# Two transformer layers written out in one block, with six expert weight slots and token tiles that pass one by one into the next layer

### What is the reference?

```python
def mixer_block(x, attn_norm, w_in, b_gate, ...):
    h = rmsnorm(x, attn_norm)
    proj = h @ w_in
    qa, ka, va, cq, ckv, kpe, glog = jnp.split(proj, cuts, axis=-1)
    ...
    ya = sliding_window_attention(qa, ka, va, a_sinks, rel_table) @ w_oa
    ...
    yb = causal_block_attention(qb, kb, vb) @ w_ob
    gates = jax.nn.sigmoid(glog + b_gate)
    ga, gb = gates[..., :D_MODEL], gates[..., D_MODEL:]
    return (ga * ya + gb * yb) @ w_o

def hier_moe(h, w_rg, b_rg, w_re, b_re, w_gate, w_up, w_down):
    # softmax over 4 groups, the best group; in it the best 2 of 8 experts
    ...
    def expert_block(args):
        xb, e = args
        return (jax.nn.silu(xb @ w_gate[e]) * (xb @ w_up[e])) @ w_down[e]
    ...

def reference(x, ...):                      # x: 1 x 512 x 1024, float32
    for l in range(DEPTH):                  # 2 layers
        x = x + mixer_block(x, attn_norm[l], w_in[l], ...)
        x = x + hier_moe(rmsnorm(x, ffn_norm[l]), ..., w_exp_gate[l], w_exp_up[l], w_exp_down[l])
    return x
```

### What does the change do?

The layer loop and the loops over experts are written out, all in one block, and the barrier between the layers is gone. The semaphores of a layer are cleared by GpSimd between the layers, ahead of the increment of `moe_done` for which every engine waits. Expert weights have six slots instead of four; the first ones are loaded from the end of the output projections of the two attention branches on, the sixth after the router's matmuls. The next layer's c1, c0 and c2 weights are issued under the last experts. At the layer's start every token tile passes by itself through combine, square, reciprocal root, norm (now on ScalarE), transpose and split, and TensorE has its projection passes between the transposes. The first block is merged in: c1 is issued ahead of the bias inputs, and the bias rows are stored after the load of g0. Gather and scatter take their index column straight, without a copy. The descriptor scratch is set to 2048 bytes of a partition.

```diff
-UNROLL = 4
-TURNS = EXP // UNROLL
-EXTRA = UNROLL
+BUFS = 4
+WSLOTS = 6
 PAD = 4096
 FIRST = 0
-XPER = EXP + 1
-CREDIT = UNROLL
+CREDIT = 4
...
-        wo_hi = [at("w_o_hi0", [P, KD, 512], F32R, 32 * K), at("w_o_hi1", [P, KD, 512], F32R, 0)]
+        wo_hi = [at("w_o_hi0", [P, KD, 512], F32R, 32 * K), at("w_o_hi1", [P, KD, 512], F32R, 170 * K)]
...
+        GU_AT, DN_AT = (0, 48, 32, 16, 80, 112), (204, 212, 64, 72, 188, 136)
+        gu_w = [at(f"expert_gate_up{s_}", [P, 2, 4 * T], F32, o_ * K) for s_, o_ in enumerate(GU_AT)]
+        dn_w = [at(f"expert_down{s_}", [P, 2, D], F32, o_ * K) for s_, o_ in enumerate(DN_AT)]
+        LOADS = [len(range(s_, EXP, WSLOTS)) for s_ in range(WSLOTS)]
...
-                sp.dma_start(pre_hot[:, :], hot).then_inc(pre_dma, 16)
-                sp.dma_start(pre_rel[0:BUCKETS, :], rel_bias).then_inc(pre_dma, 16)
-                sp.dma_start(cst[:, :], consts).then_inc(pre_dma, 16)
-                sp.dma_start(X[:, :, :], x[0].rearrange("(t p) d -> p t d", p=P)).then_inc(x_ld, 16)
-                load_first(sp, FIRST)
-                sp.wait_ge(pre_v, 5)
-
-                sp.dma_start(bias_dram, pre_bias[:, :].unsqueeze(1).broadcast_to([AH, P, BIAS_W])).then_inc(bias_st, 16)
...
-        with nc.Fori(0, L) as l:
-            with nc.Block() as block:
...
+                def load_c0(l):
+                    sp.dma_start(k_view(0, 512), w_in_cols(l, 0, 512)).then_inc(c_ld[0], 16)
+
+                def load_c1(l):
+                    sp.dma_start(k_view(1, 512), w_in_cols(l, 512, 512)).then_inc(c_ld[1], 16)
+
+                def load_c2(l):
+                    sp.dma_start(k_view(2, 160), w_in_cols(l, 1024, 160)).then_inc(c_ld[2], 16)
+                    sp.dma_start(k_view(2, BH * QK, 1280, 2), w_qb[l].rearrange("(k p) n -> p k n", p=P)).then_inc(c_ld[2], 16)
+                    sp.dma_start(slot(2, 1024, 2816), w_kvb[l]).then_inc(c_ld[2], 16)
+
+                def load_y(tt):
+                    yv = y_dram.rearrange("(t p k h) c -> t p k (h c)", p=P, k=2, h=2)
+                    sp.dma_start(yld[tt][:, :, :], yv[tt]).then_inc(yl[tt], 16)
+
+                sp.dma_start(cst[:, :], consts).then_inc(cst_ld, 16)
+                for tt in range(TT):
+                    sp.dma_start(X[:, tt, :], x[0, tt * P:(tt + 1) * P, :]).then_inc(yl[tt], 16)
+                load_rows(0)
+                load_c0(0)
+                load_c1(0)
+                sp.dma_start(pre_hot[:, :], hot).then_inc(pre_dma, 16)
+                sp.dma_start(pre_rel[0:BUCKETS, :], rel_bias).then_inc(pre_dma, 16)
+                load_c2(0)
+                for l in range(L):
 
                     def load(name, *pairs):
                         for dst, src in pairs:
                             sp.dma_start(dst, src).then_inc(w_in_dma[name], 16)
 
-                    load("c1", (k_view(1, 512), w_in_cols(512, 512)))
-                    load("c2", (k_view(2, 160), w_in_cols(1024, 160)),
-                         (k_view(2, BH * QK, 1280, 2), w_qb[l].rearrange("(k p) n -> p k n", p=P)),
-                         (slot(2, 1024, 2816), w_kvb[l]))
                     sp.wait_ge(pj, TT)
-                    load("g0", (k_view(0, 512), w_in_cols(C_GATE, 512)))
+                    load("g0", (k_view(0, 512), w_in_cols(l, C_GATE, 512)))
+                    if l == 0:
+                        sp.wait_ge(pre_v, 5)
+                        sp.dma_start(bias_dram, pre_bias[:, :].unsqueeze(1).broadcast_to([AH, P, BIAS_W])).then_inc(bias_st, 16)
...
                     def turns(rnd):
-                        for j in range(UNROLL):
+                        for e in range(WSLOTS):
                             if rnd is FIRST:
-                                if j == 0:
+                                if e == 0:
+                                    sp.wait_ge(y_ps, KD)
+                                if e == 2:
                                     sp.wait_ge(wo_ps, 4)
-                                if j == 1:
+                                if e == 3:
                                     sp.wait_ge(wo_ps, 8)
+                                if e == 5:
+                                    sp.wait_ge(lg_ps, TT)
+                                    sp.wait_ge(h2_dma, 16 * TT)
                             else:
                                 sp.wait_ge(yp, rnd * EXP + CREDIT)
-                            load_gate_up(j, j)
-                            load_down(j, j)
-
-                        def again(i, j):
-                            sp.wait_ge(gu, rnd * EXP + (i - 1) * UNROLL + j + 1 + CREDIT)
-                            load_gate_up(i * UNROLL + j, j)
-
-                        def down_again(i, j):
-                            sp.wait_ge(yp, rnd * EXP + (i - 1) * UNROLL + j + 1 + CREDIT)
-                            load_down(i * UNROLL + j, j)
-
-                        again(1, 0)
-                        with sp.Fori(1, TURNS - 1) as i:
-                            for j in range(1, UNROLL):
-                                again(i, j)
-                                down_again(i, j - 1)
-                            again(i + 1, 0)
-                            down_again(i, UNROLL - 1)
-                        for j in range(1, UNROLL):
-                            again(TURNS - 1, j)
-                            down_again(TURNS - 1, j - 1)
-                        down_again(TURNS - 1, UNROLL - 1)
+                            load_gate_up(e)
+                            load_down(e)
+                        for e in range(WSLOTS, EXP + 1):
+                            if e < EXP:
+                                sp.wait_ge(gu, rnd * EXP + e - WSLOTS + 1 + CREDIT)
+                                load_gate_up(e)
+                            if e > WSLOTS:
+                                sp.wait_ge(yp, rnd * EXP + e - WSLOTS + CREDIT)
+                                load_down(e - 1)
...
-                    sp.wait_ge(yp, EXP - 1 + CREDIT)
-                    with sp.Fori(1, L) as following:
-                        with sp.If(following == l + 1):
-                            load_first(sp, following)
-
-                    sp.wait_ge(moe_done, 1)
-                    yv = y_dram.rearrange("(t p k h) c -> t p k (h c)", p=P, k=2, h=2)
+                        sp.wait_ge(experts_done, l + 1)
+
+                    if l + 1 < L:
+                        load_rows(l + 1)
+                        sp.wait_ge(yp, EXP - 4 + CREDIT)
+                        load_c1(l + 1)
+                        sp.wait_ge(gu, EXP - 1 + CREDIT)
+                        load_c0(l + 1)
+                        load_c2(l + 1)
+
+                    sp.wait_ge(moe_done, l + 1)
                     for tt in range(TT):
-                        sp.dma_start(yld[:, tt], yv[tt]).then_inc(yl[tt], 16)
-                    for tt in range(TT):
-                        sp.wait_ge(yl[tt], 16)
-                    with sp.If(l == L - 1):
-                        for tt in range(TT):
-                            sp.wait_ge(comb, tt + 1)
-                            sp.dma_start(out[0, tt * P:(tt + 1) * P, :], X[:, tt, :]).then_inc(out_st, 16)
-                        sp.wait_ge(out_st, 16 * TT)
-
-
-                @block.scalar
-                def _(act):
-
-                    act.wait_ge(x_ld, 16)
-                    for tt in range(TT):
-                        act.activation(hT[:, 2 * tt:2 * tt + 2, :], X[:, tt, :].rearrange("p (a b) -> p a b", a=2),
-                                       ACT.Square, accum_out=stats[:, tt:tt + 1]).then_inc(x_sq, 1)
+                        load_y(tt)
+                for tt in range(TT):
+                    sp.wait_ge(comb, TT + tt + 1)
+                    sp.dma_start(out[0, tt * P:(tt + 1) * P, :], X[:, tt, :]).then_inc(out_st, 16)
+                sp.wait_ge(out_st, 16 * TT)
...
+                    def square(tt):
+                        if l == 0:
+                            act.wait_ge(yl[tt], 16)
+                        else:
+                            act.wait_ge(comb, tt + 1)
+                        act.activation(xn[:, tt, :], X[:, tt, :], ACT.Square,
+                                       accum_out=stats[:, tt:tt + 1]).then_inc(x_sq, 1)
+
+                    def x_norm(tt):
+                        act.wait_ge(rs_x, tt + 1)
+                        act.activation(xn[:, tt, :], X[:, tt, :], ACT.Copy,
+                                       scale=stats[:, 4 + tt:5 + tt]).then_inc(xn_ok, 1)
+
+                    def x_hi(tt):
+                        for kh in range(2):
+                            act.wait_ge(hT_ok, 2 * tt + kh + 1)
+                            act.activation(hT_hi[:, 4 * kh:4 * kh + 4, tt * P:(tt + 1) * P],
+                                           hT[:, 4 * kh:4 * kh + 4, tt * P:(tt + 1) * P], ACT.Copy).then_inc(hT_h, 1)
+
+                    if l > 0:
+                        act.wait_ge(moe_done, l)
+                        act.sem_inc(entered, 1)
...
```

(144 more changed lines are left out.)

496 lines of the change are left out of this document (202 added, 294 removed).

### What does the profiler show before the change?

The page is one execution under the profiler, slowest core; times in us unless marked ns, Lnnn a source line. Parts: engine busy times, 40 slices in busy tenths (PEclk is TensorE's granted clock), DMA queues, the critical chain, the costliest instruction groups (busy, mean ns, idle before and its releaser), DMA issues. The chain is left out here.

```text
span 1445.3 us, 16624 instructions
## 1 busy us (share of the span) xinstructions
PE 1195.6 (83%) x5340; PEld 678.7 (47%) x5340; DVE 557.3 (39%) x1147; ACT 447.9 (31%) x1080; POOL 379.3 (26%) x484
## 2 busy tenths in 40 slices
PE   5589999989985998887529899999899679877882
PEld 3474445547773433333228645445577634333330
DVE  5245673348423221111164367533582412121123
ACT  4113353352120332322232145534521113232230
POOL 4431100007402332222236220000362033323321
PEclk9799999999995999999959999999999779999996
DMA  6440301121056999999562211101302669999995
GB/s 193 138 106 0 117 2 57 58 82 55 3 203 247 411 409 411 412 412 410 226 229 92 59 58 59 59 1 59 117 19 102 252 248 410 411 412 411 412 396 202
DMA packets 90010, 287.62 MB, mean 199 GB/s; under 512 B 16957, under 2 KB 22164, under 8 KB 80720
## 3 DMA queue, kind: packets, MB, share of 16 engines
q1 hardware_dynamic: 74384, 263.35, 47.8%
q0 software_dynamic: 10880, 16.82, 3.2%
q10 hardware_dynamic: 4672, 6.53, 1.3%
HBM read 280.88 MB, written 24.64 MB: 211 GB/s over the span
## 5 line engine op out<-in xcount | busy, mean ns | idle before, releaser
L1176 PE MATMUL bank<-ring,xeT 128*64 128x512 f32 x1024 | 250.7, 633 | 66.3 <-DMA ring<-w_exp_up_dram 63.0
L919 PE MATMUL bank<-hT,ring 128*128 128x512 f32 x512 | 253.4, 603 | 2.4 <-ACT gate_tanh L589 1.6
L1176 PEld LDWEIGHTS bank<-ring,xeT 128*64 128x64 f32 x1024 | 86.1, 144 | 223.8 <-issue 223.8
L1605 DVE TENSOR_TENSOR gu<-bank,gu_half 64x512 f32<-64x512 f32 x64 | 43.7, 683 | 378.7 <-ACT gu_half L754 378.7
L1196 PE MATMUL bank<-ring,heT 128*64 128x512 f32 x512 | 124.0, 601 | 9.2 <-issue 3.7
L1677 POOL TENSOR_TENSOR w_oab_lo<-ring,w_oab_hi 128x512 fp32r<-128x512 f32 x32 | 46.1, 1461 | 301.9 <-ACT w_oab_hi L679 301.9
L754 ACT ACTIVATE gu_half<-bank 64x512 f32<-64x512 f32 x64 | 38.0, 594 | 272.3 <-PE bank L1176 272.3
L919 PEld LDWEIGHTS bank<-hT,ring 128*128 128x128 f32 x512 | 83.9, 191 | 64.2 <-issue 58.7
L1695 POOL DMA_INDIRECT gathered<-h_rows,cur_gather x72 | 75.5, 1049 | 61.6 <-POOL cur_gather L1692 61.6
L1703 POOL DMA_INDIRECT y_rows<-y_expert,cur_scatter x64 | 65.7, 1027 | 56.6 <-POOL cur_scatter L1700 55.7
L1405 DVE TENSOR_REDUCE unit_stats<-bank 128x1 f32<-128x128 f32 (+3 forms) x64 | 31.5, 492 | 125.2 <-PE bank L978 125.2
(11 more groups left out here) (195 smaller groups left out, 2031.3 us busy)
## 6 DMA issues: line engine op xcount, KB each, us to landing
ring<-w_exp_gate_dram SPq DMA_DIRECT2D x64, 1024.0 KB, 18.0
ring<-w_exp_up_dram SPq DMA_DIRECT2D x64, 1024.0 KB, 22.7
ring<-w_exp_down_dram SPq DMA_DIRECT2D x64, 1024.0 KB, 22.0
ring<-w_in_dram SPq DMA_DIRECT2D x12, 2048.0 KB, 7.9
ring<-w_o_dram SPq DMA_DIRECT2D x4, 2048.0 KB, 11.7
y_loaded<-y_rows SPq DMA_DIRECT2D x8, 1024.0 KB, 7.9
ring<-w_oa_dram SPq DMA_DIRECT2D x4, 1024.0 KB, 9.8
ring<-w_ob_dram SPq DMA_DIRECT2D x2, 2048.0 KB, 8.2
```

Source lines behind the costliest of these rows:

```text
L919: ins = pe.matmul(b[:, :], w[:, k, col:col + P], hT[:, k, :], start=k == 0, stop=k == KD - 1)
L1176: ins = pe.matmul(bank[2 + j % 2][n * SLOTS:(n + 1) * SLOTS, :], xeT[:, j % 2, c, n * SLOTS:(n + 1) * SLOTS], w[:, n * 4 + c], start=c == ...
```

### How long did it take before?

| | |
|---|---|
| median of 3 runs | 1446.7 us (1446.51 to 1447.09) |
| profiled execution | 1447.07 us, span 1445.3 us, granted TensorE clock 0.932 |
| busy | PE 1195.6 us (83%), PEld 678.7, DVE 557.3, ACT 447.9, POOL 379.3 |
| DMA | 287.62 MB, mean 199 GB/s; q1, the queue of the weights, takes 47.8% of the span of the 16 DMA engines |

### What happened to the run time?

Faster: a run takes 3.2% less time than it did.

The changed kernel takes 1400.6 us (1399.6 to 1404.6) against 1446.9 us before: ratio 0.9682, 95% interval 0.9661 to 0.9703, that is 46 us faster. The profiled execution has a span of 1399.2 us. The forecast was 1375 us with a range up to 1398 us, so the direction was right and the gain forecast too large by half.

A forecast was written before the change was run, and what follows sets the result against it. The experts were taken to be bound by weight loads (DMA share 0.95). Gains of 33 (slots), 17 (between layers) and 21 us (start) summed to 71 us, or 1376 us, taken as 1375 us; range 1357 to 1398 us.

The forecast's parts named there:

- Extra slots: Expert stages: six slots leave 26 experts to reload instead of 28, 17 us off each layer, about 33 us in all.
- Start: Kernel start: c1 issued ahead of the bias removes PE's 17.36 us wait, tiles passing singly add about 4: 21 us.
- the 4 us of gain from the tiles: Kernel start: token tiles passing singly were to give about 4 us more.
- Between the layers: From y loads to first projection: splits done during the loads, one tile's chain alone remaining; about 17 us off 34.2.
- The slower ending: Expert stages: written-out code fetched too slowly, 1.3 us lost per expert, 83 us given back, about 1458 us; slower chance 0.03.

### Why was the prediction right in its direction and too large in its size?

The kernel became 46 us faster (1446.9 to 1400.6 us, ratio 0.9682, interval 0.9661 to 0.9703), where 71 us were forecast. The main cause of the gain is the pair of extra expert slots: with only four experts loaded ahead, all else as changed, the kernel took 1432.9 us, 32 us more. The second cause is the bias store moved behind the first weights: that alone, in the kernel before, gave 19.4 us (1428.0 us). The two make about 52 us, more than the whole gain of 46. The rest of the change took about 5 us back: the tile by tile start with its new orders lost 8.7 us in layer 1, and the boundary between the layers, with the same start behind it, gained 3.8 us.

**Extra slots, 33 us forecast, 31.7 us measured: right.** The forecast counted 28 reloaded experts in 236.8 us, 8.5 us each, and took two off each layer. From the first reload of a slot to the last down matmul the stage fell from 246.3 to 230.4 us in layer 1 and from 244.3 to 228.5 us in layer 2, 31.7 us together. The DMA share of the stage is 1.02 and 0.98, and PE is busy 207 of 230 us: the bound is the same, with two experts fewer to bring. With four experts ahead the stretch was 245.6 us again.

**Start, 21 us forecast, 10.8 us measured: the wait was sized rightly, the new start was not.** The forecast took 17 us for the removed wait of TensorE (17.36 us, with c1 behind the bias store in SP's queue) and added 4 us for tiles passing singly. The store and ScalarE's fetch behind it, moved alone, gave 19.4 us. But against that kernel the changed one issues the load of g0, the weights that wait for the fourth tile's first projection, 8.7 us later (58.7 against 50.1 us). The step that failed is the 4 us of gain from the tiles, which is a loss of 8.7 us. Three orders stand out in the trace: the norm moved to ScalarE stands in front of the c0 split, so c0, landed at 20.1 us, is split from 25.6 us and PE waits 7.6 us for it; VectorE waits 5.8 us for the bias product ahead of its first reduction; and TensorE has the transposes of the normed rows ahead of the last passes, where it waits 1.3 and 2.6 us. The first is easily read too high: the first projection starts at 26.3 us, and with the old start at 25.5 us, so 7.8 of the 8.7 us arise behind it. Mended one at a time the three gave 0, 0 and about 2 us. All mended, the kernel took 1391.3 us, 9 to 11 us less, and issued the g0 load of layer 1 at 50.5 us. So the three orders together made the g0 load late. Some 4 to 5 us of the time they gave back lie in layer 2, where the late transposes act too. How much of layer 1's loss is each one's cannot be said, since they hide one another, and up to the first reload of an expert slot 4.5 us of it remain unexplained.

**Between the layers, 17 us forecast, 3.8 us measured: the largest miss.** The forecast took the 34.2 us from the y loads (the scattered expert rows, loaded again) to the first projection down to 17, and let everything else stand. Three things came otherwise. That stretch is 21.8 us: the first y tile lands 6.5 us after its issue, not 4.9; the combine takes 4.0 us, not 2.6, with GpSimd splitting c0 beside it; and the rest takes 11.3 us, not 10. The cause of the late landing stays open. With c1 and c2 loaded behind the y loads instead of ahead of them it was 6.5 us again. ScalarE issues five small loads from 696.46 us, right beside the y loads at 696.38 us; at the end of layer 2, where it issues none, the first y tile lands in 4.8 us. No run moved them. The y loads themselves are issued 11.3 us after the last down matmul, not 9.7. The last scatter, beside weight loads in both kernels, lands 5.7 us after its issue (7.1 before), but from its landing to the y loads it takes 3.9 us where it took 0.7. Of that, 1.0 us is the queue's drain and the clearing of the semaphores; another 2.1 us stand at the end of layer 2 too, where nothing is cleared (2.8 us from landing to y loads, 0.7 before). With c1 and c2 behind the y loads the scatter landed in 2.4 us and the y loads came after 8.0 us. And the four tiles' first projections up to the g0 load, 23.8 us before, now take 30.8 us: two of the tiles' transposes fall inside, PE waits 2.6 us for tile 1's normed rows, and behind that idle time the granted clock was 0.59 of full speed from 745.6 to 749.0 us, so most of that stretch at 1.2 GHz, where a matmul of this size shows 0.63 us instead of 0.39. In sum 12.4 gained, 1.6 and 7.0 given back. What failed is the step from "the first tile starts earlier" to "the stage ends earlier".

The runs show what set the end instead. From the y loads to the g0 load it took 58.0 us before, 54.9 us with all of the change but TensorE's order, 52.6 us as changed, and 47.6 us with the transposes of the first two tiles' normed rows moved behind the last pass. So the interleaving gave 2.3 us there, and the place of the two transposes cost 5.0 us, of which 4.2 us remained at the first reload of an expert slot. The missing barrier was not run apart.

**The slower ending, code fetched too slowly in the expert stages, did not come.** A gain of 15.9 us per layer where 17 were forecast leaves room for about 1 us in 32 experts. Loading the next layer's weights under the last experts, as part of the change, gave nothing that a run shows: without it for c1 and c2 the time was 1399.5 us. For c0 it was not undone.

The slowed combine bears on the Trainium skill, page "SBUF — State Buffer", section "SBUF: two separate sides": VectorE operations with two SBUF inputs and GpSimd operations that read SBUF share one port pair, which one of them holds for a whole instruction. The trace agrees in kind: the first combine's operations take 1.83 and 2.17 us beside GpSimd's split, 1.28 us in the kernel before without it. No run here took GpSimd's work away from beside them.

The bias store's cost bears on the Trainium skill, page "DMA: Bandwidth & Descriptors", section "Rules for kernel authors": a DMA whose outermost dimension is smaller than 16 is confined to that many engines at most; here the outermost dimension is the 8 heads. The trace is in line with it, the DMA share being 0.57, about nine of 16 engines with other loads beside the store, at 91 GB/s between 30 and 40 us, but no run changed the store's shape.

### What carries over to other kernels?

Where a stage is bound by weight loads, count how many tiles are left to load once it begins: each further slot filled ahead takes off one tile's load time, here 8 us for each expert and layer, and the estimate holds. A pipeline made finer at a stage's start is worth what its last tile and its slowest engine's chain allow, not the head start of its first tile; compute the new stretch to the stage's end with each engine's order. And where several in-order engines each have a badly placed step, mend them together before judging any one of them: here the three gave about 2, 0 and 0 us alone and 9 to 11 us together.

### What did the runs show of the hardware that was not expected?

A store of 1.5 MB to DRAM, 8 source rows broadcast to 128 copies each, stood ahead of two weight loads whose issues then took 32.6 us on SP's queue, and 8.4 us with the store moved behind them. It kept the DMA engines 0.57 to 0.66 busy at 91 to 160 GB/s, on the path of everything behind it; moved behind the g0 load it cost nothing that shows, since the kernel gained 19.4 us where PE had waited 17.4. The clearing of the layer's semaphores ahead of the increment that all wait for is cheap:

```profile
L1782 POOLq EVENT_SEMAPHORE_RANGE_CLEAR  x1: 697/697/697, 695.7 to 695.7; - x1
```

It takes 0.7 us, started at 695.7 us. Not expected was what stands between the last scatter's landing and the y loads beside it: 2.1 us in each layer that the kernel before did not have.

```profile
L1773 POOLq COMPARE_BRANCH  x2: 53/56/58, 692.6 to 1377.3; - x2
L1781 POOLq DRAIN  x1: 332/332/332, 695.3 to 695.3; - x1
```

In layer 1, 2.6 us lie between GpSimd's branch at 692.6 us and its next instruction. The branch jumps over the code of the later expert rounds, which is far longer when written out; that this is the cause was not tried and stays open.
